# Conditions first, and four weight buffers for the modulation of a two-layer trunk

## The edit

The lines that follow are the core of it. The constants lose three tables that nothing reads (320 of their columns). ScalarE issues five loads, waits for the turned rows, makes Silu and the copy, and then issues the other loads. The modulation's weights get a ring `mst` of four buffers, of which the first two are the memory of `wst`; TensorE no longer waits for a group's end to release a buffer, as SyncE waits for the group's own semaphore.

```diff
-LOADS = N_MOD + len(GROUPS) + 2
+LOADS = len(GROUPS) + 2
 WRING = 2
+MRING = 4
...
-                    ("iota", 64), ("before", 128), ("after", 128), ("ident64", 64), ("cc", 256), ("ss", 256)):
+                    ("ident64", 64), ("cc", 256), ("ss", 256)):
...
+        mst = [view(at, KT, 512) for at in (6144, 10240, 14336, 25088)]
...
+        mload = [sem(f"mload{i}", 16 * N_MOD // MRING) for i in range(MRING)]
...
         def sync_program(sp):
             for layer in range(DEPTH):
 
-                for g, (src, n) in enumerate(loads(layer)):
-                    k = layer * LOADS + g
-                    if k >= WRING:
-                        sp.wait_ge(wfree.sem, k - WRING + 1)
-                    if g == N_MOD + len(GROUPS):
-
-                        sp.wait_ge(houtv.sem, houtv.n(layer, 2 * len(out_tiles(layer))))
-                    if layer and g == 0:
-
-                        sp.wait_ge(used.sem, used.n(layer - 1, USES * NE))
+                if layer:
+                    sp.wait_ge(used.sem, used.n(layer - 1, USES * NE))
+                for g in range(N_MOD):
+                    if g >= MRING:
+                        sp.wait_ge(modmm.sem, modmm.n(layer, g - MRING + 1))
                     if g == 2:
                         for r in range(2):
                             sp.dma_start(modrow[r:r + 1, :], t["b_mod"][layer:layer + 1, :]).then_inc(bmod.sem, 16)
+                    sp.dma_start(mst[g % MRING], t["w_mod"][layer][:, g * 512:(g + 1) * 512]
+                                 .rearrange("(f p) n -> p f n", p=P)).then_inc(mload[g % MRING].sem, 16)
+                for g, (src, n) in enumerate(loads(layer)):
+                    k = layer * LOADS + g
+                    if g < WRING:
+
+                        sp.wait_ge(modmm.sem, modmm.n(layer, N_MOD - MRING + g + 1))
+                    if k >= WRING:
+                        sp.wait_ge(wfree.sem, k - WRING + 1)
+                    if g == len(GROUPS):
+
+                        sp.wait_ge(houtv.sem, houtv.n(layer, 2 * len(out_tiles(layer))))
                     sp.dma_start(wst[k % WRING][:, :, 0:n], src.rearrange("(f p) n -> p f n", p=P)) \
                         .then_inc(wload[k % WRING].sem, 16)
...
-            for n, (dst, src) in enumerate(ins):
-                act.dma_start(dst, src).then_inc((s_first if n < N_FIRST else s_in).sem, 16)
+            for dst, src in ins[:N_FIRST]:
+                act.dma_start(dst, src).then_inc(s_first.sem, 16)
             act.wait_ge(s_rowsT.sem, 1)
+            nc.scalar.activation(condT[:, :], ps[:, 7, 68:84], ACT.Silu).then_inc(s_cond.sem, 1)
             nc.scalar.activation(rowsT[:, :], ps[:, 7, 0:84], ACT.Copy).then_inc(s_cond.sem, 1)
-            nc.scalar.activation(condT[:, :], ps[:, 7, 68:84], ACT.Silu).then_inc(s_cond.sem, 1)
+            for dst, src in ins[N_FIRST:]:
+                act.dma_start(dst, src).then_inc(s_in.sem, 16)
...
-            pe.wait_ge(s_cond.sem, 2)
+            pe.wait_ge(s_cond.sem, 1)
...
         def pe_mod(pe, layer):
             cT = condT[:, :].rearrange("p (v f) -> p f v", v=2)
             for g in range(N_MOD):
-                w = staged(pe, layer, g)
+                pe.wait_ge(mload[g % MRING].sem, mload[g % MRING].n(layer, 16 * (g // MRING + 1)))
+                w = mst[g % MRING]
                 if g >= 2:
                     pe.wait_ge(modadd.sem, modadd.n(layer, g - 1))
                 for f in range(KT):
                     ins = nc.tensor.matmul(ps[0:2, g % 2, :], lhsT=cT[:, f, :], rhs=w[:, f, :],
                                            start=(f == 0), stop=(f == KT - 1))
                 ins.then_inc(modmm.sem, 1)
-
-                pe.wait_ge(modmm.sem, modmm.n(layer, g + 1))
-                pe.sem_inc(wfree.sem, 1)
             pe.wait_ge(modadd.sem, modadd.n(layer, N_MOD))
```

More of the change, by code:

```diff
@@ L113, in constants @@
     put("causal1", s64 >= t64)
-    put("iota", t64)
-    put("before", c < p)
-    put("after", c > p)
     put("ident64", s64 == t64)
@@ L472, in loads @@
         def loads(layer):
-            w_mod, w_in, w_out = t["w_mod"], t["w_in"], t["w_out"]
-            for g in range(N_MOD):
-                yield w_mod[layer][:, g * 512:(g + 1) * 512], 512
+            w_in, w_out = t["w_in"], t["w_out"]
             for c0, n, _ in GROUPS:
@@ L707, in pe_proj @@
                 if g != last_g:
-                    w, last_g = staged(pe, layer, N_MOD + g), g
+                    w, last_g = staged(pe, layer, g), g
                 if u >= 6:
@@ L1628, in pe_out @@
             for g in range(2):
-                w = staged(pe, layer, N_MOD + len(GROUPS) + g)
+                w = staged(pe, layer, len(GROUPS) + g)
                 for n, i in enumerate(outs):
```

## The program it belongs to

```python
def reference(x, c, ctx, c_ctx, w_mod, b_mod, ...):
    cond_lat = jax.nn.silu(c)[:, None, :]
    cond_ctx = jax.nn.silu(c_ctx)[None, None, :]
    x_lat, x_ctx = x, ctx                       # 512 and 256 rows of 1024
    for l in range(DEPTH):                      # DEPTH = 2
        m_lat = jnp.split(cond_lat @ w_mod[l] + b_mod[l], 6, axis=-1)   # 1024 x 6144
        m_ctx = jnp.split(cond_ctx @ w_mod[l] + b_mod[l], 6, axis=-1)
        y_lat, y_ctx = _token_mixing(
            _modulate(x_lat, m_lat[0], m_lat[1]), _modulate(x_ctx, m_ctx[0], m_ctx[1]), ...)
        x_lat = x_lat + m_lat[2] * y_lat
        x_lat = x_lat + m_lat[5] * _expert_choice_ffn(_modulate(x_lat, m_lat[3], m_lat[4]), ...)
        ...                                     # the same for x_ctx in layer 0
    return x_lat
```

## Baseline

| | |
|---|---|
| median of 3 runs | 3901.55 us |
| the profiled execution's own time | 3915.78 us |
| its span in the profile | 3914.0 us |
| TensorE matmul (PE) busy | 3239.1 us, 83% |
| VectorE (DVE) busy | 2296.5 us, 59% |
| ScalarE (ACT) busy | 1742.8 us, 45% |
| matmuls of the modulation, L657, 384 passes | 174.7 us |
| modulation weights: issue to landing, median of 24 loads | 8.1 us |
| rate of the transfers over 0 to 25 us | 333 GB/s |

### One profiled run, no edit

One profiled execution on the slowest core, in us unless ns is written; L12 is line 12 of the kernel. 1 busy time (PEld: TensorE's weight loads), 2 busy tenths in 40 slices (PEclk: granted clock), 3 DMA queues, 4 the chain that ended last, 5 costly groups with the idle time before them and its releaser, 6 DMA issues.

```text
span 3914.0 us, 59293 instructions
## 1 busy us (share of the span) xinstructions
PE 3239.1 (83%) x24115; PEld 2335.5 (60%) x24115; DVE 2296.5 (59%) x2989; ACT 1742.8 (45%) x2289; POOL 359.9 (9%) x100
## 2 busy tenths in 40 slices
PE   6899977766859998989988999787658588888887
PEld 1465767655436666666642566677554466666666
DVE  0140564677247777777741043555782678788887
ACT  1111531223136777767740114422231477777776
POOL 0000000000011112111100000000000122222122
PEclk9999977856979999999999999888558788888888
DMA  7310000001167988889865110000002589898996
GB/s 248 111 49 32 1 1 3 3 2 45 41 238 286 354 333 322 327 322 353 323 244 204 44 54 1 1 3 3 2 33 113 224 327 343 330 347 341 346 347 252
DMA packets 180704, 680.24 MB, mean 174 GB/s; under 512 B 15435, under 2 KB 25759, under 8 KB 180383
## 3 DMA queue, kind: packets, MB, share of 16 engines
q1 hardware_dynamic: 166088, 637.81, 42.9%
q0 software_dynamic: 6144, 20.98, 2.3%
q10 hardware_dynamic: 8283, 18.67, 1.2%
HBM read 656.44 MB, written 20.97 MB: 173 GB/s over the span
## 4 chain that ended last, share of the span: by engine, by line
PE 65%; DVE 14%; DMA 8%; ACT 6%; issue 6%; ACTq 1%; SPq 0%; POOL 0%; DVEq 0%; PEldq 0%
PE ps L1835 14%; PE ps L718 13%; PE ps L1865 11%; PE ps L1290 5%; DMA gu<-in_moe_w_gate 4%; PE ps L1635 4%; PE ps L657 3%; PE ps L1873 2%; PE ps L973 2%; ACT hi L1947 2%; DMA arena<-in_w_mod 2%; DMA gu<-in_moe_w_up 2%; DVE gu_lo L2096 2%; PE ps L951 1%; PE ps L964 1%
## 5 line engine op out<-in xcount | busy, mean ns | idle before, releaser
L2096 DVE TENSOR_TENSOR gu_lo<-gu,hi 128x2816 fp32r<-128x2816 f32 x256 | 781.4, 3086 | 327.7 <-ACT hi L1947 289.5
L1947 ACT ACTIVATE hi<-gu 128x2816 fp32r<-128x2816 f32 x256 | 643.0, 2551 | 192.4 <-DMA gu<-in_moe_w_up 147.7
L1835 PE MATMUL ps<-hi,xsplit 128*96 128x512 f32 (+3 forms) x2304 | 602.3, 410 | 73.7 <-ACT hi L1947 53.0
L1835 PEld LDWEIGHTS ps<-hi,xsplit 128*96 128x96 f32 (+1 forms) x2304 | 425.3, 190 | 198.6 <-ACT hi L1947 63.7
L718 PE MATMUL ps<-arena 128*128 128x512 f32 (+2 forms) x1536 | 503.4, 488 | 7.3 <-PE ps L718 4.5
L2096 DVE TENSOR_TENSOR down_lo<-down,hi 128x1024 fp32r<-128x1024 f32 (+1 forms) x256 | 404.0, 1619 | 64.0 <-ACT hi L1947 64.0
L1835 PE MATMUL ps<-gu_lo,xsplit 128*96 128x512 f32 (+3 forms) x1536 | 400.9, 399 | 40.8 <-DVE gu_lo L2096 40.8
L1947 ACT ACTIVATE hi<-down 128x1024 fp32r<-128x1024 f32 (+1 forms) x256 | 347.5, 1375 | 177.8 <-PE ps L1865 127.5
L718 PEld LDWEIGHTS ps<-arena 128*128 128x128 f32 x1536 | 289.7, 190 | 212.5 <-issue 187.2
L1835 PEld LDWEIGHTS ps<-gu_lo,xsplit 128*96 128x96 f32 (+1 forms) x1536 | 280.2, 188 | 134.4 <-DVE gu_lo L2096 70.9
L2176 POOL DMA_INDIRECT arena<-xn_rows,row_of x32 | 53.2, 1662 | 2158.0 <-DVE row_of L2087 2153.4
(11 more groups left out here) (290 smaller groups left out, 4453.3 us busy)
## 6 DMA issues: line engine op xcount, KB each, us to landing
gu<-in_moe_w_gate SPq DMA_DIRECT2D x256, 704.0 KB, 13.6
gu<-in_moe_w_up SPq DMA_DIRECT2D x256, 704.0 KB, 5.2
down<-in_moe_w_down SPq DMA_DIRECT2D x64, 2048.0 KB, 13.2
arena<-in_w_mod SPq DMA_DIRECT2D x24, 2048.0 KB, 8.1
down<-in_moe_w_down SPq DMA_DIRECT2D x32, 1536.0 KB, 17.3
arena<-in_w_in SPq DMA_DIRECT2D x6, 2048.0 KB, 8.0
arena<-in_w_out SPq DMA_DIRECT2D x4, 2048.0 KB, 10.2
arena<-in_w_in SPq DMA_DIRECT2D x4, 1536.0 KB, 6.8
```

Of the source, the lines that this page charges most:

```text
L1835: ins = nc.tensor.matmul(ps[0:lhs.shape[1], 3 * m + b, 0:n], lhsT=lhs, rhs=w[:, c0 + 512 * b:c0 + 512 * b + n], start=(row == 0 and stage ...
L1947: nc.scalar.activation(hi_part(p, is_last), whole(p), ACT.Copy).then_inc(hi_a.sem, 1)
L2096: nc.vector.tensor_tensor(lo_part(p), whole(p), hi_part(p, is_last).bitcast(F32), ALU.subtract) \
```

## Timing with the edit

Change in run time: -0.52%.

The changed kernel takes 3881.82 us, median of 6 runs (3869.62 to 3887.41), against 3901.22 us (3893.87 to 3906.54, 6 runs) before: ratio 0.9948, 95% interval 0.9931 to 0.9965, so 0.5% faster, 14 to 27 us. The forecast was 3880 us.

A forecast was written before the change was run, and what follows sets the result against it. The prediction took the modulation stage to be bound by weight-load latency, in layer 0 also by its late start. Savings of 13 us in layer 0 and 8 us in layer 1 sum to 21 us, giving 3880 us, range 3871 to 3890.

The forecast's parts named there:

- The ring hides the loads' landing: Layer 0 modulation: with four buffers loads are hidden from group 2 on; ten groups take 70 us where 77.8 passed.
- A group at 7.04 us, ten groups at 70: Modulation: a weight group takes 7.04 us on TensorE, so layer 0's last ten groups take 70 us.
- The early start: Layer 0: Silu ahead of ScalarE's remaining loads lets group 2 start near 40 us instead of 48.01.
- The conditions ready (condT) near 11.5 us: Start of layer 0: Silu after the turning and one table load of 1.28 us give condT near 11.5 us.
- Groups 0 and 1 run at once: Start of layer 0: once condT is ready, the first two weight groups run at once.
- Group 2 waits for the first add: Layer 0: VectorE's first bias add waits for ScalarE's Exp behind loads ending near 36.5 us; group 2 starts near 40.
- Group 2 at 48.01 us before: Layer 0 before the change: group 2 taken to start at 48.01 us, its ten groups to end at 125.81.
- restart after idle time: Layer 0: TensorE restarting after 12 us idle costs about 2 us of the 15 saved, leaving 13 us.
- Layer 1: three groups at 8.96 us and nine at 7.04, 90.2 us: Layer 1 modulation: after the first load lands, twelve groups take 90.2 us instead of 97.9, 8 us less.
- The way to slower: Layer 0: queued weights delay small loads, first add at 71 us, modulation ends 18 us later; near 3911 us, slower 0.03.

## Looking back

### Why the prediction was right, and which of its steps missed

The main cause: the modulation (the product of the conditions with twelve groups of weights, numbered 0 to 11, in each layer) got rid of idle time on TensorE. In layer 0 group 2 starts at 39.53 us instead of 50.00, as ScalarE no longer issues all its loads before Silu. In both layers the ten groups from there on run back to back, in 71.33 us instead of 75.81 and in 70.54 us instead of 77.46, as their weights lie ready in a deeper ring and TensorE no longer waits for each group's own end. That is 10.5 + 4.5 us in layer 0 and 6.9 us in layer 1, together 21.9 us; to the start of the projections it is 22.1 us. These are single traces, in which layer 1's modulation differs by up to 2.4 us where nothing in it was changed. The prediction had 21 us, and the medians differ by 19.4 us (14 to 27).

- *The ring hides the loads' landing.* Right: the depth is shown to be needed. With the new order but two buffers, at either way of releasing them, ten groups of layer 0 took 76.5 and 77.0 us; with three buffers 70.87, with four 71.33. Layer 1, from its first load to its last product, took 105.3 to 108.7 us in the three kernels with two buffers and 100.5 to 101.4 us in the four with three or four. Three buffers are enough, as a load of 8 to 9 us then has two groups, about 14 us, to land.
- *A group at 7.04 us, ten groups at 70.* One term is missing. Before, TensorE waited for each group's own end, so neighbouring groups started 7.34 us apart even with their weights there; the change dropped that wait, and they start 6.87 us apart. With two buffers dropping it gave nothing (77.0 against 76.5 us). With a deep ring it is worth an estimated 4.2 us in each layer's ten groups, so more of the gain than the landing itself, about 2.7 us; in layer 0 the restart at the lower clock took 2.4 us of it back. No run kept the wait in a deep ring, so this split is not shown.
- *The early start.* The size was right, 39.53 us where 40 was forecast for group 2. The new order alone, with two buffers, brought the projections of layer 0 forward by 8.8 us, the four buffers alone by 6.2 us, both by 15.1 us. In the medians the new order alone gave 4.1 us (interval from 1 us slower to 10 us faster) and the four buffers alone 12 us.
- *The conditions ready (condT) near 11.5 us, by a table load of 1.28 us behind the turning.* Missed. condT was ready at 9.67 us: the table load ran at 3.11 us, while ScalarE waited. The Trainium skill, page "ScalarE: Activation LUTs", section "What ACT_TABLE_LOAD costs", gives about 1283 ns for the load and about 2.66 us with a drain for each switch of tables; the first agrees with this trace (1.28 us), the second does not: before, ScalarE's copy ended at 29.69 us and Silu started at 31.01 us with a table load between them, 1.32 us for the whole switch. The start was set by the weights instead, at 12.04 us, so the time came out near.
- *"Groups 0 and 1 run at once."* Missed. Group 1 waited 2.13 us for its weights. It cost nothing, as group 2 was held longer by the first bias add.
- *Group 2 waits for the first add, behind the Exp and ScalarE's loads.* Right: it waited 7.03 us for it. With the Exp moved ahead of these loads group 2 started at 34.93 us and the projections at 124.36 instead of 128.94 us. But only 4.6 of the 7.03 us came back, for the weights, moved beside x, then held it for 5.08 us. That second bound was not in the prediction.
- *Group 2 at 48.01 us before.* Misread: 48.01 us is where the chain shows the issue of the next load. Group 2 started at 50.00 us. So the start gained 10.5 us where the prediction had 8. The ten groups gained 4.5 where it had 7.8 less 2 for the restart after idle time; the restart cost about 2.4 us (71.33 against 68.9 at 6.87 us a group). The prediction's terms give 13.8 us, which it put at 13, against 15.0 measured: the errors nearly cancel, and that is luck.
- *Layer 1: three groups at 8.96 us and nine at 7.04, 90.2 us.* Measured 90.72 us (1993.24 to 2083.96), but of other parts: groups 0 and 1 in 15.74 us, then 4.44 us of waiting for weights, then ten groups in 70.54 us. Only one of the first two was slow, and the wait for group 2's weights, 4.28 us before, stayed. There x is read back on the other queue, with about 400 GB/s moved in all. Group 2 started 29.8 to 30.1 us after the stage's first load in all seven kernels, with two, three or four buffers. So the buffers do not bound these first 30 us, and the rate points to the transfers; no run took x away to show it.
- *The way to slower*, small loads held back by queued weights. It exists, in small: with four buffers and the old order, ScalarE's last issue ended at 31.50 instead of 28.16 us, and the first product came 3.3 us later. With two buffers and the new order the first add came at 34.89 us, with four at 38.71. At most it took 3 to 4 us of the gain, where the prediction's case had 31 us.

The Trainium skill, page "DMA: Bandwidth & Descriptors", section "Issuing engines are not separate DMA queues", says that transfers issued from different engines run on the same DMA engines and interleave. These traces agree: behind the first landing of each layer the changed kernel has two waits for weights left, 2.13 us in layer 0 and 4.44 us in layer 1; both fall where x is read through ScalarE's queue, and 404 and 389 GB/s are moved in them. With two buffers and the new order a weight load issued beside x took 16.40 us to land, where the median in the kernel before is 8.1 us.

The profiles show 46 us between the two kernels, and only 22 of them are the modulation. 17 us lie in the stretch with layer 0's experts, which took 972 us in the kernel before, but also 972.06 us with three buffers and 971.99 us with the Exp moved, both with the new order. It took 951.28 us with four buffers and the old order. It goes with ScalarE's waits for the experts' gate weights, 26.6 us in the kernel before and 16.0 us in the changed one, and 28.8, 29.2 and 12.2 us in the three others just named. So it varies with the execution and is left out of the account; why those weights land later in some executions stays open. Another 6.7 us lie in layer 1 behind its modulation, 1771.2 against 1764.4 us; the five other kernels, of all makes, took 1767.7 to 1770.3 us there, so most of that too is the one execution.

### What to carry to other kernels

Where a load takes longer to land than one step of work, two buffers leave a wait on every second load or so; one more buffer took all of it away here, and the fourth brought nothing. Ask also what releases a buffer: where the engine waits for the end of its own step to do so, steps cannot run back to back (7.34 us from start to start here against 6.87), and by these rows a deeper ring alone would not mend that. An engine's queue that issues loads holds all its later compute: look for the small operation behind them on which another engine waits in order, and move it ahead, then ask which transfer bounds next. When a gain is some 0.5%, take it stage by stage from the traces, for one execution's span can move as much in a stage that the change does not touch.

### What the runs showed of the hardware that was not expected

- A table load of ScalarE ran before the wait of its activation: issued at 3.11 us, with the activation at 9.49 us.
- Loads of 4 to 64 KB held ScalarE's sequencer for up to 9.30 us each at their issue, while x, ctx (3 MB together) and the modulation's weights were being moved; moving them behind the conditions did not shorten that (16 loads in 26.4 us, from 9.50 to 35.91 us, against 25.0 us before). SyncE's issue of the small b_mod loads at 1.87 us took 6.81 us, behind two loads of 2 MB.
- In the changed kernel TensorE fell to the lower level, 1.2 GHz, for part of a group after idle stretches of 2.1 us (granted clock 0.80 over the next group) and 7.0 us (0.64 over the next 7.04 us). The length of the idle stretch does not settle it: in the kernel before, the group after an idle stretch of 2.11 us took 7.03 us, all of it at full pace, and in layer 1 the group after 3.51 us (new order, two buffers) took 7.03 us where the one after 4.27 us (before) took 8.73.
- In the very first group of the changed kernel, 9.60 us long, the granted clock reads 1.00, though its first passes lie 0.85 us apart as at the lower level, and 0.43 us at the upper one. With four buffers and the old order the first passes lie as far apart, again at a reading of 1.00. The runs do not explain these readings.
